# Another sequence of the seven block products in the MLP's down projection, with its squares on ScalarE

## The diff under test

The seven products get one sequence for all pairs (ORDER), each pair using three banks, with the banks of even and odd pairs apart (4, 5, 6 and 2, 3, 7). Four products open a bank, three accumulate on one that was read before. Each product is added into one or two half tiles of `h`, where before some went into three or four. The squares of the hidden tiles move from VectorE to ScalarE, with the counts of squares and differences parted. All four weight sums have two buffers; one of them lies where the table `keep` was loaded, so this load is moved behind the first MLP. The low-part split of an up unit is moved ahead of the differences, the early blocks and the first two additions get other places, and the first ring slot of a pair is given back after its third block and the last sum, instead of after all seven blocks.

```diff
                 q = QUADS * (STEPS * (n // 2) - 1) + k // 2
-                nc.scalar.wait_ge(sg("h_new"), 7 * q + (6 if k % 2 else 7))
+                nc.scalar.wait_ge(sg("h_new"), 7 * q + (7 if k % 2 else 5))
         def add_squares(eng, n, ks=range(1, KT - 1)):
...
-        FIRST = ((A11, B11, 4), (S1, T1, 5), (A12, B21, 6), (S2, T2, 7), (S3, T3, 0), (A22, T4, 1), (S4, B22, 5))
-        NEXT = ((A11, B11, 0), (S2, T2, 1), (S3, T3, 2), (A12, B21, 0), (S1, T1, 1), (A22, T4, 2), (S4, B22, 1))
+        ORDER = ((A11, B11, 0), (S1, T1, 1), (A12, B21, 2), (S2, T2, 0), (S4, B22, 1), (A22, T4, 2), (S3, T3, 0))
         SETS = ((4, 5, 6), (2, 3, 7))
-        PRODUCTS = [FIRST] + [tuple((a_, b_, SETS[p_ % 2][c_]) for a_, b_, c_ in NEXT) for p_ in range(1, QUADS)]
-        OPENS = [range(6)] + [range(3)] * (QUADS - 1)
-        READ = [{6: 2}] + [{3: 1, 4: 2, 5: 3, 6: 5}] * (QUADS - 1)
-        CLEAR = [{}, {2: (1, 4)}, {0: (2, 1), 1: (2, 7), 2: (2, 3)}, {0: (2, 4), 1: (2, 7), 2: (2, 6)}]
-        SPLITS = [(B11,), (B21, B22), (T1, T2), (T3, T4)], [(B11,), (T1,), (B21,), (T2,), (T3,), (B22,), (T4,)]
+        OPENS = (0, 1, 2, 5)
+        READ = {3: 1, 4: 2, 5: 3, 6: 4}
+        CLEAR = {0: 7, 1: 5, 2: 6}
+        SUMS = (S1, S2, S4, S3)
+        SPLITS = [(B11,), (B21, B22), (T1, T2), (T3, T4)], [(B11,), (T1,), (B21,), (T2,), (B22,), (T4,), (T3,)]
         SPLIT_STEP = 3 * len(SPLITS[0]) + len(SPLITS[1])
-        SQ_PAIR = 6
-        SQ_STEP = SQ_PAIR * QUADS + 1
+        SQ_STEP = GROUP + 1
+        DIFFS = (T1, T2, T4, T3)
         LEAD = 5
...
         s_at = at["cum0"][0]
-        sums = [cst[:, s_at + BLK * e:s_at + BLK * (e + 1)] for e in range(3)] + [
-            region(NHID + NWST + BLK * e, BLK) for e in range(3)]
+        s_at4 = (at["sin"][0], at["causal"][0])
+        sums = {S1: [cst[:, s_at:s_at + BLK], cst[:, s_at + 2 * BLK:s_at + 3 * BLK]],
+                S2: [cst[:, s_at + BLK:s_at + 2 * BLK], region(NHID + NWST, BLK)],
+                S3: [region(NHID + NWST + BLK * e, BLK) for e in (1, 2)],
+                S4: [cst[:, a_:a_ + BLK] for a_ in s_at4]}
         def step_no(n, i):
...
-        def made_no(n, i, p, op):
...
-            order = (B11, T1, B21, B22, T2, T3, T4) if p == QUADS - 1 else (B11, T1, B22, T2, T3, T4)
-            return SQ_STEP * step_no(n, i) + SQ_PAIR * p + order.index(op) + 1
+        def sq_no(n, i, j, e=1):
...
+            return SQ_STEP * step_no(n, i) + j + 1 + (e if j == GROUP - 1 else 0)
...
+        def diff_no(n, i, p, op):
...
+            return len(DIFFS) * (QUADS * step_no(n, i) + p) + DIFFS.index(op) + 1
         def half(v, e):
...
         def sum_at(q, block):
-            return sums[{S1: 2 * (q % 2), S2: 2 * (q % 2) + 1, S3: 4, S4: 5}[block]]
+            return sums[block][q % 2]
         def block_at(b, e):
...
         def pe_product(n, i, p, r):
             q = QUADS * step_no(n, i) + p
-            _, op, bank_ = PRODUCTS[p][r]
+            _, op, bank_ = ORDER[r]
+            bank_ = SETS[p % 2][bank_]
             nc.tensor.wait_ge(sg("s_lo"), 7 * q + r + 1)
-            if r in CLEAR[p]:
-                back, adds = CLEAR[p][r]
-                nc.tensor.wait_ge(sg("h_new"), 7 * (q - back) + adds)
-            if p == 0 and r == 4:
-                nc.tensor.wait_ge(bank_free, up_bank(n, i, GROUP - 2) + 3)
+            if r in CLEAR and p >= 2:
+                nc.tensor.wait_ge(sg("h_new"), 7 * (q - 2) + CLEAR[r])
             if p == 1 and r == 0:
                 nc.tensor.wait_ge(bank_free, up_bank(n, i, GROUP - 1) + 3)
-            if r in READ[p]:
-                nc.tensor.wait_ge(sg("h_new"), 7 * q + READ[p][r])
+            if r in READ:
+                nc.tensor.wait_ge(sg("h_new"), 7 * q + READ[r])
             b = 7 * p + r
...
                     mm = nc.tensor.matmul(ps[:, bank_, 0:HALF], a[:, k * P:(k + 1) * P], hid[:, x, op, k, :],
-                                          start=(r in OPENS[p] and k == 0 and e == 0), stop=(k == QUADS - 1 and e == 2),
+                                          start=(r in OPENS and k == 0 and e == 0), stop=(k == QUADS - 1 and e == 2),
                                           skip_group_check=True)
...
+        def act_hid_square(n, i, j, e=None):
...
+            if e == 0:
+                nc.scalar.wait_ge(sg("half_out"), step_no(n, i) + 1)
+            else:
+                nc.scalar.wait_ge(bank_free, up_bank(n, i, j) + 3)
+            v = sq[:, j % 2, :] if e is None else half(sq[:, j % 2, :], e)
+            nc.scalar.activation(v, v, ACT.Square).then_inc(sg("hid_sq"), 1)
...
         def act_hid(n, i, p, x):
             ops = SPLITS[p == QUADS - 1][x]
-            nc.scalar.wait_ge(sg("hid_sq"), made_no(n, i, p, ops[-1]))
+            if ops[0] in DIFFS:
+                nc.scalar.wait_ge(sg("hid_t"), max(diff_no(n, i, p, op) for op in ops))
+            elif ops[0] == B11:
+                nc.scalar.wait_ge(sg("hid_sq"), sq_no(n, i, 2 * p))
+            else:
+                nc.scalar.wait_ge(sg("hid_sq"), sq_no(n, i, 2 * p + 1, 1 if ops[-1] == B22 else 0))
             nc.scalar.activation(hid_at(0, ops, p), operands(ops), ACT.Copy).then_inc(sg("hid_hi"), 1)
         def dve_hid(n, i, p, x):
...
             q = QUADS * step_no(n, i) + p
-            block = PRODUCTS[p][r][0]
+            block = ORDER[r][0]
             if b >= 8:
...
             else:
-                nc.scalar.wait_ge(sg("s_sum"), 4 * q + (S1, S2, S3, S4).index(block) + 1)
+                nc.scalar.wait_ge(sg("s_sum"), 4 * q + SUMS.index(block) + 1)
                 src = sum_at(q, block)
...
         def dve_block(n, i, b):
...
             q = QUADS * step_no(n, i) + p
-            block = PRODUCTS[p][r][0]
+            block = ORDER[r][0]
             src = raw(q, block) if block in (A11, A12, A22) else sum_at(q, block)
...
-        EARLY_BLOCKS = {4: (0, 1), 6: (2, 3), 7: (4,)}
+        EARLY_BLOCKS = {4: (0,), 5: (1, 2)}
         def act_ffn(n, u0, more=True):
...
                 last = i == STEPS - 1
-                for j in range(GROUP):
+                for j in range(GROUP - 1):
                     if j < GROUP - 2:
...
                     if j == GROUP - 2:
+                        act_block(n, i, 3)
+                    act_hid_square(n, i, j)
+                    if j == GROUP - 2:
                         act_hid(n, i, QUADS - 1, 0)
                         act_hid(n, i, QUADS - 1, 1)
-                    elif j == GROUP - 1:
-                        for x in range(2, 7):
-                            act_hid(n, i, QUADS - 1, x)
                     else:
...
                         act_block(n, i, b)
+                act_block(n, i, 4)
+                act_hid_square(n, i, GROUP - 1, 0)
+                act_hid(n, i, QUADS - 1, 2)
+                act_hid_square(n, i, GROUP - 1, 1)
+                for x in range(3, 7):
+                    act_hid(n, i, QUADS - 1, x)
                 for m in range(7 * QUADS):
...
         def dve_difference(n, i, p, op):
             if op == T1:
-                nc.vector.wait_ge(sg("hid_sq"), made_no(n, i, p, B11))
+                nc.vector.wait_ge(sg("hid_sq"), sq_no(n, i, 2 * p))
                 x, y_ = half(sq[:, 0, :], 1), operand(B11)
             elif op == T2:
-                nc.vector.wait_ge(sg("hid_sq"), made_no(n, i, p, B22))
+                nc.vector.wait_ge(sg("hid_sq"), sq_no(n, i, 2 * p + 1))
+                nc.vector.wait_ge(sg("hid_t"), diff_no(n, i, p, T1))
                 x, y_ = operand(B22), operand(T1)
...
             else:
-                nc.vector.wait_ge(sg("hid_sq"), made_no(n, i, p, T2))
+                nc.vector.wait_ge(sg("hid_t"), diff_no(n, i, p, T2))
                 x, y_ = operand(B21), operand(T2)
-            nc.vector.tensor_tensor(operand(op), x, y_, ALU.subtract).then_inc(sg("hid_sq"), 1)
+            nc.vector.tensor_tensor(operand(op), x, y_, ALU.subtract).then_inc(sg("hid_t"), 1)
         def dve_up(n, u0, i, j):
...
                                            scalar=0.0, in1=pairs(rtf), op0=ALU.max, op1=ALU.mult).then_inc(bank_free, 1)
-            nc.vector.wait_ge(bank_free, up_bank(n, i, j) + 3)
-            nc.vector.tensor_tensor(sq[:, j % 2, :], sq[:, j % 2, :], sq[:, j % 2, :], ALU.mult)\
-                .then_inc(sg("hid_sq"), 1)
         def dve_up_half(n, u0, i, e):
...
                 nc.vector.wait_ge(w_used, u0 + GROUP * i + j + 1)
-            ins = nc.vector.scalar_tensor_tensor(out=v, in0=ps[:, 2 + e, 0:HALF], scalar=0.0, in1=half(rtf, e),
-                                                 op0=ALU.max, op1=ALU.mult)
-            if e == 0:
-                dlink(ins)
-            else:
-                ins.then_inc(bank_free, 1)
-                nc.vector.wait_ge(bank_free, up_bank(n, i, j) + 3)
-            nc.vector.tensor_tensor(v, v, v, ALU.mult).then_inc(sg("hid_sq"), 1)
+            nc.vector.scalar_tensor_tensor(out=v, in0=ps[:, 2 + e, 0:HALF], scalar=0.0, in1=half(rtf, e),
```

(61 more changed lines are left out.)

## The computation

```python
def _sq_relu_mlp(x, w_up, w_down):
    return jnp.square(jax.nn.relu(x @ w_up)) @ w_down

# for each of the DEPTH = 2 layers, after its mixer:
hp = hp + _sq_relu_mlp(_rmsnorm(hp, ln_ffn[l]), w_up[l], w_down[l])
hs = hs + _sq_relu_mlp(_rmsnorm(hs, ln_ffn[l]), w_up[l], w_down[l])
# D_MODEL = 1024, D_FF = 4096, all float32
```

## The kernel as it stood

| | before |
|---|---|
| median of 3 runs | 1840.07 us (1831.21 to 1840.17) |
| the profiled execution's own time | 1834.85 us |
| its span | 1832.9 us |
| PE (TensorE matmul) busy | 1685.5 us (92%) |
| PEld (TensorE weight load) busy | 1578.5 us (86%) |
| DVE (VectorE) busy | 1244.7 us (68%) |
| ACT (ScalarE) busy | 715.7 us (39%) |
| POOL (GpSimd) busy | 448.7 us (24%) |
| mean granted TensorE clock | 0.939 of full speed |
| chain that ended last | PE 63%, DVE 25%, issue 6%, ACT 2% |

### One profiled run, no edit

How to read it: one execution, slowest core, us unless ns; L and a number is a source line. 1 busy time by engine, 2 the same in 40 slices (tenths; PEclk the granted TensorE clock), 3 DMA queues, 4 the chain that set the end, 5 groups by cost and what they waited for, 6 DMA issues and landing times.

```text
span 1832.9 us, 34040 instructions
## 1 busy us (share of the span) xinstructions
PE 1685.5 (92%) x13982; PEld 1578.5 (86%) x13982; DVE 1244.7 (68%) x2072; ACT 715.7 (39%) x1333; POOL 448.7 (24%) x443
## 2 busy tenths in 40 slices
PE   6899987899899999999899999688899999999996
PEld 6888855788799999999899998566689999999996
DVE  6599958673648879696963332466664877969696
ACT  5234535332433334242431224566643333424242
POOL 1135300171021313130330000555511121313033
PEclk9999979887999999999999999776689999999998
DMA  7111220100221321212122222111122132121211
GB/s 218 36 58 59 105 70 1 47 4 1 98 75 64 116 70 70 95 67 104 58 93 81 81 81 79 50 50 50 50 83 77 62 116 70 70 92 73 100 64 71
DMA packets 37369, 133.25 MB, mean 73 GB/s; under 512 B 4832, under 2 KB 7856, under 8 KB 36704
## 3 DMA queue, kind: packets, MB, share of 16 engines
q1 hardware_dynamic: 35552, 122.11, 19.1%
q0 software_dynamic: 1088, 6.25, 1.0%
q10 hardware_dynamic: 576, 2.73, 0.4%
HBM read 119.90 MB, written 10.84 MB: 71 GB/s over the span
## 4 chain that ended last, share of the span: by engine, by line
PE 63%; DVE 25%; issue 6%; ACT 2%; DMA 1%; POOL 1%; SPq 0%; POOLq 0%; DVEq 0%; ACTq 0%
PE ps L463 32%; PE ps L644 12%; PE ps L2059 3%; DVE h L826 3%; DVE hid L677 3%; DVE wsp L439 2%; DVE cst L753 1%; DVE wst L704 1%; PE ps L2515 1%; DMA ring<-in_w 1%; DVE sq L765 1%; DVE arena L1621 1%; PE ps L2564 1%; DVE best L1623 1%; DVE sq L762 1%
## 5 line engine op out<-in xcount | busy, mean ns | idle before, releaser
L463 PE MATMUL ps<-x_hi,wsp 128*128 128x296 f32 x3840 | 695.6, 302 | 22.3 <-DVE wsp L439 16.3
L463 PEld LDWEIGHTS ps<-x_hi,wsp 128*128 128x128 f32 x3840 | 578.2, 189 | 30.6 <-DVE wsp L439 21.8
L463 PE MATMUL ps<-x_lo,wsp 128*128 128x296 f32 x1920 | 418.6, 299 | 0.0
L435 ACT ACTIVATE wsp<-ring 128x1024 fp32r<-128x1024 f32 x136 | 144.0, 1060 | 531.7 <-PE ps L463 478.0
L463 PEld LDWEIGHTS ps<-x_lo,wsp 128*128 128x128 f32 x1920 | 314.6, 190 | 0.0
L644 PE MATMUL ps<-hid,wst 128*128 128x296 f32 x1536 | 219.3, 301 | 15.9 <-DVE h L826 15.9
L644 PEld LDWEIGHTS ps<-hid,wst 128*128 128x128 f32 x1536 | 213.6, 190 | 18.2 <-issue 18.2
L439 DVE TENSOR_TENSOR wsp<-ring,wsp 128x1024 fp32r<-128x1024 f32 x136 | 177.4, 1304 | 60.1 <-ACT wsp L435 59.2
L644 PE MATMUL ps<-hid,wsp 128*128 128x296 f32 x1152 | 165.5, 301 | 7.9 <-DVE wsp L704 5.2
L644 PEld LDWEIGHTS ps<-hid,wsp 128*128 128x128 f32 x1152 | 159.2, 188 | 12.5 <-DVE wsp L704 12.5
L862 POOL TENSOR_TENSOR cst<-ring 128x512 f32<-128x512 f32 x32 | 43.2, 1350 | 501.4 <-issue 454.2
(11 more groups left out here) (395 smaller groups left out, 2783.7 us busy)
## 6 DMA issues: line engine op xcount, KB each, us to landing
ring<-in_w SPq DMA_DIRECT2D x200, 512.0 KB, 3.3
arena<-in_shgrn SPq DMA_DIRECT2D x8, 512.0 KB, 3.6
out_hgrn_s<-arena SPq DMA_DIRECT2D x8, 512.0 KB, 2.9
arena<-in_kvpages SPq DMA_DIRECT2D x16, 192.0 KB, 2.4
h<-in_x SPq DMA_DIRECT2D x4, 592.0 KB, 8.2
out_y<-xn SPq DMA_DIRECT2D x1, 2368.0 KB, 7.0
arena<-in_sdelta POOLq DMA_DIRECT2D x1, 2048.0 KB, 7.9
out_delta_s<-arena POOLq DMA_DIRECT2D x1, 2048.0 KB, 7.4
```

The costliest lines, as they stand in the source:

```text
L435: nc.scalar.activation(wsp[:, j % 2, 0, :], ring[:, j % SLOTS, :], ACT.Copy).then_inc(w_hi, 1)
L463: mm = nc.tensor.matmul(ps[:, 2 * (j % 2) + e, 0:HALF], a[:, k * P:(k + 1) * P], b[:, k, e * HALF:(e + 1) * HALF], start=(k == order[0] an ...
```

## Measured

| | before | after |
|---|---|---|
| median | 1838.67 us (1831.21 to 1840.17, 4 runs) | 1814.53 us (1812.97 to 1819.55, 4 runs) |
| span of the profiled execution | 1832.9 us | 1812.8 us |
| DVE busy | 1244.7 us | 1171.1 us |
| ACT busy | 715.7 us | 760.7 us |
| PE busy, same 13982 matmuls | 1685.5 us | 1679.8 us |

A forecast was written before the change was run, and what follows sets the result against it. TensorE sets the MLPs' pace, so only its starving on VectorE can be gained, at most 23.5 us; 13 us plus 4 us saved, less 1.5 us, net 15.5 us, from 1840 to about 1824 us, 8 in 10 between 1813 and 1834.

The forecast's parts named there:

- what starves and why: MLP down projections: TensorE starves at the products' start (11.76 us busy of 14.00) and in MLP 1's last step (38.51 of 46.00).
- 4 of 7.5 us: Last step of the first MLP: 4 us of 7.5 us TensorE idle time vanish, as VectorE stays nearly full there.
- 5 us of queue: VectorE's queue ahead of the first products: about 5 us shorter by squares moved to ScalarE, 1 us by additions.
- the ceiling of 23.5 us: All MLP steps: the most to gain is TensorE's waits, 18.3 us for additions into h plus 5.2 us for split weight blocks.
- the 17 us forecast: TensorE idle time in the MLPs: 13 of 16 us vanish outside the first MLP's last step, 4 of 7.5 us in it.
- double-buffered sums and earlier ring slots add no work: MLP weight sums and ring: second buffers and slots given back earlier add no work; no time was charged for them.
- its way to the slow side: Eight hand-overs: GpSimd's sums stretch VectorE and squares' round trips make TensorE wait 3 us more each; about 1860 us; slower 0.06.
- 1.5 us more ahead of the final norm: Kernel's end: tile 7 of h is final only with the last addition, its square follows; about 1.5 us more.

## Looking back

### Why the prediction came true, and where it was off

The prediction was 1824 us, 1813 to 1834; 1814.53 us lies near the low end. The direction and the place were right, the terms of the sum only in part.

**Main cause.** At the hand-overs from the up stage to the products, and through the last step of the first MLP, TensorE starved on VectorE's queue: 23.5 us of waits ahead of products before (7.5 us of them in that last step), 6.8 us after, and 21.1 us less from first to last product over both MLPs (715.9 to 694.8 us; "the stretches" below). Two parts carry this. The squares moved to ScalarE without the rest shortened the stretches by 5.6 us. The new sequence of products and additions, with the squares on VectorE and one buffer each for the sums S3 and S4, shortened them by 12.8 us; both together, with these single buffers, by 25.8 us, more than the two added; the second buffers took back 4.7 to 5.2 us of that. The sequence came with other places for the early blocks and the first two additions, an earlier low-part split and a moved load, and no run takes these apart. With the squares alone the wait for additions stayed at 18.2 us: at a hand-over the second pair's fourth product waited 1.5 us for an addition into three places, 1.07 us long. With the new sequence, two buffers and the squares still on VectorE, the first addition stood behind them and the fourth product idled 1.69 us; 0.74 us with single buffers, 0.17 us with the whole change.

**Step: what starves and why.** The prediction put the loss in VectorE's queue at the products' start and in the last step of the first MLP. That held. In the last step it forecast 4 of 7.5 us; idle time fell from 7.49 to 3.31 us. It gave the squares 5 us of queue and the additions 1 us, which read as if the squares would do it; the squares alone took 4.6 us off the wait for split blocks and 0.1 us off the one for additions (most squares of a step lie in the up stage, where TensorE was busy for 57.00 of 57.00 us anyway), while the sequence was worth 12.8 us by itself, when S3 and S4 are single-buffered. It also left out a wait that the new sequence adds: in the first pair of a step a product now waits for an addition from the fourth on, where before only the seventh did. This is the 1.69 us above: the new sequence depends on a short queue there.

**Step: the ceiling of 23.5 us.** This is a term that was mis-sized. The visible waits fell by 16.7 us, as the 17 us forecast, but the stretches fell by 21.1 us. Idle time also hides inside recorded matmuls: in the stretches, at a granted clock of 1.00 in both kernels, the same matmuls took 692.1 us busy before and 688.0 us after (685.4 us with S3 and S4 in one buffer again), single ones up to 448 ns before and 376 ns after, with medians of 298 to 299 ns in both. The Trainium skill, page "Perfetto Trace Analysis", section "Tensor Engine Instruction (MATMUL, LD_WEIGHTS)", says that a matmul's end is an estimate and no observation; by that rule short waits can vanish into busy time, and this trace agrees, with 4.1 us less busy time for the same work.

**Step: "double-buffered sums and earlier ring slots add no work".** No work, but time: with S3 and S4 in one buffer again and the ring as changed the stretches took 689.6 us, 5.2 us less than the whole change. With two buffers GpSimd does eight sums ahead of the products instead of six or seven, and a subtraction of VectorE beside them takes 1.55 us where it otherwise takes 0.46 us: the first difference of a pair had a median of 1.543 us over 13 in the second MLP, and 0.466 us with single buffers. The whole kernel's times, 1812.08 and 1814.53 us (four runs each), are too close to show these 5.2 us. The prediction had this stretching, together with round trips to ScalarE for each square, as its way to the slow side. The stretching was real, but not of 3 us a hand-over: it took back 5 of 26 us in all eight together, and (with the ring's slot) 7.6 us where VectorE still squared. Of the round trips, waits of VectorE for ScalarE of 1.00 and 0.52 us stand in the trace at one hand-over, at which TensorE idled 0.17 us. The Trainium skill, page "SBUF — State Buffer", section "SBUF: two separate sides", states an exclusive lock between a GpSimd instruction that reads SBUF and a VectorE one with two inputs in SBUF. The trace agrees: three subtractions in a row took 1.57, 1.56 and 1.55 us beside sums of 1.55 and 1.52 us, while an addition of a product, which has one input in PSUM, averaged 0.457 us over 96 of MLP 2, and one at 1555.64 us took 0.46 us inside a GpSimd sum of 1.81 us.

**Step: 1.5 us more ahead of the final norm.** The right mechanism, mis-sized: the end took 4.0 us more (18.7 to 22.7 us), 3.2 us of it between the last addition and the final scaling (4.92 to 8.12 us). The norm's first matmuls start 3.07 us after the start of the last addition instead of 1.11 us, and the norm's matmuls take 3.50 us instead of 2.26 us, which goes with a lower granted clock (below). With the tiles squared in their natural order the end took 18.9 us, though the whole kernel's time, 1815.08 us, did not show it above the spread of the rest.

**The rest.** Of the profiled difference of 20.1 us, -3.5 us lie between the MLPs, where the computing code is the same and profiles range over 10 us. So 21.1 us of gain less 4.0 us at the end, 17.1 us, can be put down to the change; the forecast was 15.5 us. That these lie so close is in part luck: 4.1 us more gained in the stretches than the 17 us forecast stand against 2.5 us more lost at the end than the 1.5 us forecast. The medians, 24.1 us apart, have an interval of about 16 to 28 us (1.52% and 0.85% of 1838.67 us), which holds this.

### What to carry to other kernels

Where an engine starves at a hand-over, look at which instruction it waits for and at everything ahead of that one in the other engine's queue; parts that shorten the same queue must be judged together: the squares alone gave 5.6 us, the sequence alone 12.8 us and both 25.8 us, with single-buffered sums. Extra buffers let an idle engine run ahead, and are only good if it does not then stretch the busy one at the worst place; holding GpSimd back here was worth 5 us in the MLPs' products. When an accumulation order changes, check which output is final last, and what the end of the kernel does first.

### What the runs showed of the hardware

- Beside back-to-back GpSimd sums of 1.52 to 1.55 us, VectorE finished one two-input subtraction per sum in the three cases shown by the trace of the kernel with the squares put back, whether it had 512 columns (1.57 us, otherwise 0.68 us) or 296 (1.55 and 1.56 us, otherwise 0.46 us). The small ones lost most.
- The last norm's eight matmuls took 3.50 us after TensorE had idled for 3.10 us, and 2.26 us after 1.15 us of idling before the change. The granted clock was 0.63 of full speed in that stretch (1793.5 to 1797 us), between the levels of 2.4 and 1.2 GHz, and 1.00 before the change (1814 to 1818 us). After the change:

```profile
1790.00:1793.50 3.50, 0.42 (x4) 0.18 (x2) 0.77 (x1) 1.28 (x2) 1.44 (x1) 1.00 0.00 0
1793.50:1797.00 3.50, 3.47 (x8) 2.00 (x8) 0.00 (x0) 0.00 (x0) 0.00 (x0) 0.63 0.00 0
```

Before it, the matmuls and their stretch:

```profile
1815.61 1.26 PE L372 MATMUL ps<-rn,cst 128*128 128x296 f32 x4 [1.15 <-POOL rn L331]
...
1816.71 1.16 PE L372 MATMUL ps<-sq,cst 128*128 128x296 f32 x4
...
1814.00:1818.00 4.00, 2.73 (x12) 1.67 (x10) 0.46 (x1) 0.83 (x3) 1.44 (x1) 1.00 0.00 0
```

The idling alone does not decide it. Five kernels with the new sequence idled for the same 3.10 us here; in four the clock fell (0.51 to 0.65 over the next 3.5 us, matmuls 3.3 to 4.0 us), and in the one with single buffers and the early ring slot it stayed at 1.00 and the matmuls took 2.26 us. That kernel's end took 21.4 us and not 22.7 us. So 1.2 us of the slower end is clock, on top of the longer chain, and it need not come in every execution.
- What stays open: the output's transfer landed in 7.7 us in all six kernels with the new sequence and in 7.0 us in the two without it, with the same bytes; no run explains it.
